# One core, mLSTM heads: first scores and key copy ahead of the last value chunk, branch B's drains ahead of the next head's low parts

## The diff under test

On PE, the function `scores` is defined ahead of the value loop, and `scores(0)` is called ahead of chunk 8 (the last one) rather than behind it. Its waits go with it. On ACT, `keys(0)` stands ahead of drain B rather than behind it. On DVE, in the second half of `xm`, each add from the fourth on moves up one place: add 3 ahead of `xm_lo`, add 4 ahead of the silu product, add 5 ahead of `xc_lo`; adds 6 and 7 stay outside. No instruction is added or removed, and no wait either.

```diff
@@ PE, head @@
+            def scores(c):
+                if c == 0:
+                    pe.wait_ge(w_colz, 1)
+                    pe.wait_ge(s_drB, b0 + 1)
+                    pe.wait_ge(s_drA, a0 + 2)
+                k0, t0, n = KEY0[c], COL0[c], CLEN[c]
+                nc.tensor.matmul(ps[:, 6 + c % 2, 0:n], kz[:, k0:k0 + CH], preq[:, t0:t0 + n], start=True, stop=True)
+                nc.tensor.transpose(ps[:, 2 + 3 * (c % 2), 0:P], kz[:, k0:k0 + CH],
+                                    small[:, S_ID:S_ID + P]).then_inc(m_s_mm, 1)
             for c in range(NCH):
                 if c == 6:
                     pe.wait_ge(s_drB, b0 + 1)
+                elif c == NCH - 1:
+                    scores(0)
...
             mm.then_inc(s_chunk, 1)
-            def scores(c):
...
-            scores(0)
             scores(1)
@@ ACT, head @@
             nc.scalar.activation(vt3[:, 0:6, 0:DV], half_v(0, 6), ACT.Copy).then_inc(s_drA, 1)
-            act.wait_ge(s_chunk, c0 + 2)
-            nc.scalar.activation(vt3[:, 6:NCH, 0:DV], half_v(3, NCH - 6), ACT.Copy).then_inc(s_drB, 1)
...
             keys(0)
+            act.wait_ge(s_chunk, c0 + 2)
+            nc.scalar.activation(vt3[:, 6:NCH, 0:DV], half_v(3, NCH - 6), ACT.Copy).then_inc(s_drB, 1)
             keys(1)
@@ DVE, xm @@
                     stt(conv1, preq[:, k:k + COLS], bp[:, cb, k:k + 1], conv1, ALU.mult, ALU.add, m_conv)
+                other(3)
                 dve.wait_ge(m_xhi, 2 * h + cb + 1)
                 tt(xm_lo[:, cb, :], preq[:, TAIL:], xm_hi[:, cb, :].bitcast(F32), ALU.subtract, m_xlo)
-                other(3)
+                other(4)
                 dve.wait_ge(m_sig, 2 * h + cb + 1)
                 tt(conv1, conv1, conv2, ALU.mult, m_silu)
...
-                other(4)
+                other(5)
                 dve.wait_ge(m_chi, 2 * h + cb + 1)
@@ DVE, head @@
-                done = 5
+                done = 6
                 xm(h + 1, c0 + 6, (a0 + 4, b0 + 4), add)
```

## The program it belongs to

```python
xm_c, conv_m_new = causal_conv(xm, conv_m, cw_m, cb_m)      # 4 taps
xm_c = jax.nn.silu(xm_c).reshape(B, S, H_ML, DH_IN)         # DH_IN = 256
xv = xm.reshape(B, S, H_ML, DH_IN)
q = jnp.einsum('bshc,hck->bshk', xm_c, wq) * (DK ** -0.5)   # DK = 128
k = jnp.einsum('bshc,hck->bshk', xm_c, wk)
v = jnp.einsum('bshc,hcv->bshv', xv, wv)                    # DV = 256
...
s = jnp.einsum('bthk,bshk->btsh', qc, kc) * w_intra         # per chunk
num = jnp.einsum('btsh,bshv->bthv', s, vc) + w_inter[..., None] * jnp.einsum('bthk,bhvk->bthv', qc, C)
den = jnp.sum(s, axis=2) + w_inter * jnp.einsum('bthk,bhk->bth', qc, n)
h = num / jnp.maximum(jnp.abs(den), jnp.exp(-m_t))[..., None]
C_new = decay[..., None, None] * C + jnp.einsum('bsh,bshv,bshk->bhvk', wk, vc, kc)
...
y_b = jax.nn.sigmoid(zm) * h_m.reshape(B, S, D_ML)
... jax.nn.sigmoid(gb) * (y_b @ wpb)                        # branch B: 2048 -> 1024
```

## Where the time went without the edit

| | |
|---|---|
| median of 3 runs | 2244.81 us |
| the profiled execution's own time | 2246.67 us |
| its span, first to last instruction | 2244.9 us |
| PE busy | 2160.8 us, 96% |
| DVE busy | 1524.6 us, 68% |
| POOL busy | 1144.8 us, 51% |
| ACT busy | 667.2 us, 30% |
| mean granted clock of TensorE | 0.986 |

### Profiler output for the unedited kernel

One profiled execution on the slowest core, in us unless ns is written; L12 is line 12 of the kernel. 1 busy time (PEld: TensorE's weight loads), 2 busy tenths in 40 slices (PEclk: granted clock), 3 DMA queues, 4 the chain that ended last, 5 costly groups with the idle time before them and its releaser, 6 DMA issues.

```text
span 2244.9 us, 37278 instructions
## 1 busy us (share of the span) xinstructions
PE 2160.8 (96%) x14230; PEld 2130.5 (95%) x14230; DVE 1524.6 (68%) x1578; ACT 667.2 (30%) x850; POOL 1144.8 (51%) x783
## 2 busy tenths in 40 slices
PE   7999999999999999999999998989999999898998
PEld 6999999999999999999999998979999999898988
DVE  6576767165757667676757546477777578989866
ACT  4443434113223232323232212232222242433322
POOL 4556555342434334243434243458777768787660
PEclk9999999999999999999999998999999999999999
DMA  3212113431211111121212124423434564433312
GB/s 123 67 58 67 57 57 103 148 95 43 76 55 52 60 47 60 47 64 43 67 45 74 37 84 131 129 80 123 153 128 144 181 199 166 148 105 126 113 61 81
DMA packets 88577, 207.53 MB, mean 92 GB/s; under 512 B 8848, under 2 KB 14096, under 8 KB 87472
## 3 DMA queue, kind: packets, MB, share of 16 engines
q1 hardware_dynamic: 62960, 132.58, 19.2%
q10 hardware_dynamic: 25536, 73.83, 9.7%
HBM read 157.03 MB, written 49.34 MB: 92 GB/s over the span
## 4 chain that ended last, share of the span: by engine, by line
PE 75%; DVE 13%; issue 5%; ACT 3%; DMA 2%; POOL 2%; DVEq 0%; SPq 0%; ACTq 0%; POOLq 0%
PE ps L809 42%; PE ps L1032 21%; PE ps L1131 3%; DVE vt L1709 2%; PE ps L930 2%; DVE acc L1712 2%; DVE form_lo L1712 2%; PE ps L958 1%; DVE tmp L1712 1%; PE ps L976 1%; PE ps L979 1%; DVE snap L1712 1%; ACT vt L1141 1%; DVE xm_lo L1712 1%; PE ps L984 1%
## 5 line engine op out<-in xcount | busy, mean ns | idle before, releaser
L687 POOL TENSOR_TENSOR w_hi<-w_raw,ones 128x512 fp32r<-128x512 f32 x218 | 264.9, 1215 | 837.3 <-PE ps L809 809.1
L809 PE MATMUL ps<-u_hi,w_hi 128*128 128x364 f32 x1560 | 348.1, 331 | 17.1 <-POOL w_lo L690 9.6
L690 POOL TENSOR_TENSOR w_lo<-w_raw,w_hi 128x512 fp32r<-128x512 f32 x218 | 348.3, 1598 | 17.1
L809 PE MATMUL ps<-u_hi,w_lo 128*128 128x364 f32 x1560 | 344.8, 329 | 0.0
L809 PE MATMUL ps<-u_lo,w_hi 128*128 128x364 f32 x1560 | 344.3, 329 | 0.0
L809 PEld LDWEIGHTS ps<-u_hi,w_hi 128*128 128x128 f32 x1560 | 271.0, 189 | 19.6 <-issue 10.6
L809 PEld LDWEIGHTS ps<-u_lo,w_hi 128*128 128x128 f32 x1560 | 271.7, 188 | 0.0
L809 PEld LDWEIGHTS ps<-u_hi,w_lo 128*128 128x128 f32 x1560 | 271.6, 188 | 0.0
L1032 PE MATMUL ps<-form_hi,hi 128*128 128x274 f32 x784 | 169.8, 299 | 27.2 <-DVE small L1712 17.0
L1032 PE MATMUL ps<-form_hi,w_hi 128*128 128x274 f32 x776 | 163.9, 292 | 6.9 <-DVE small L1712 6.5
L1032 PE MATMUL ps<-form_hi,lo 128*128 128x274 f32 x784 | 168.0, 297 | 0.0
(11 more groups left out here) (286 smaller groups left out, 4511.6 us busy)
## 6 DMA issues: line engine op xcount, KB each, us to landing
w_raw<-in_w SPq DMA_DIRECT2D x290, 256.0 KB, 2.6
stage<-hid_forms SPq DMA_DIRECT2D x42, 548.0 KB, 4.0
rstd<-in_w SPq DMA_DIRECT2D x42, 256.0 KB, 2.7
hid_forms<-acc ACTq DMA_DIRECT2D x12, 822.0 KB, 6.6
bc<-out_rows ACTq DMA_DIRECT2D x8, 1092.0 KB, 6.1
hid_forms<-stage ACTq DMA_DIRECT2D x6, 1096.0 KB, 4.4
hid_forms<-acc ACTq DMA_DIRECT2D x6, 1096.0 KB, 4.4
acc<-in_x_t SPq DMA_DIRECT2D x8, 546.0 KB, 8.3
```

What stands on the lines that cost most here:

```text
L687: nc.gpsimd.tensor_tensor(w_hi[:, c, :], w_raw[:, c, :], one, ALU.mult).then_inc(s_whi, 1)
L690: nc.gpsimd.tensor_tensor(w_lo[:, c, :], w_raw[:, c, :], w_hi[:, c, :].bitcast(F32), ALU.subtract).then_inc(s_wlo, 1)
L809: mm = nc.tensor.matmul(slots[slot][:, t, :], w, r(k)[:, t * TW:(t + 1) * TW], start=(k == 0 and n == 0), stop=(k == last_k and n == 2))
```

## Measured

About level: a run takes 0.24% less time than it did.

The changed kernel takes 2240.38 us, the median of 9 runs (2236.75 to 2243.1), against 2244.81 us, the median of 9 runs before (2243.35 to 2249.76). The two medians lie 4.4 us apart. The ratio, which is estimated from all the runs of both, is 0.9976, 95% interval 0.9968 to 0.9985: 5.4 us faster, between 3.4 and 7.2. The forecast was 6.8 us and 2238.0 us. The profiled execution took 2239.98 us with a span of 2238.2, 6.7 us under the span before.

A forecast was written before the change was run, and what follows sets the result against it. PE, busy 96% of the span, was taken to bound the kernel, so only its stops could be won. Branch B's -7.6 us and +0.8 us for scores and key copy made -6.8 us: 2238.0 us, range 2235.0 to 2241.5.

The forecast's parts named there:

- Branch B: Seven heads: moving add 3 ahead of `xm_lo` removes PE's stop at block 5, 1.09 us each, 7.6 us in all.
- The cover: Time by which adds in branch B end before PE needs them: 1.1, 0.6 and 0.6 us for adds 3, 4, 6.
- clock term: Granted clock between PE's stops in the heads read as 1.00, the upper level, so nothing was added to the sum.
- Rival (c): Branch B's stop moves on to block 6, 0.5 to 0.7 us a head return: 2241.5 to 2243 us; chance 0.10.
- rival (e): Slower: the key product waits as DVE's two-SBUF-input operations lose more turns to POOL; 2250 us; chance 0.05.
- Scores and key copy: Eight heads: the `kt` stop becomes two, 0.38 and 0.29 us; +0.1 us a head, +0.8 us in all.
- rival (b): Moving scores(0) and keys(0) costs its upper bound, +2.4 us, both waits ending 0.1 us later: 2239.6 us; chance 0.10.
- part two: The move of scores(0) and keys(0), in eight heads: +0.1 us a head, +0.8 us in all.
- the range: Whole kernel: 2235.0 to 2241.5 us.
- the narrower 2236.5 to 2239.5: Whole kernel: the span of times in us counted as the forecast itself, chance 0.64.

The follow-up runs named there:

- the first experiment: Only the order of the adds on DVE changed, against the kernel before: median 2236.88 us of 8 runs, ratio 0.9963 (0.9951 to 0.9975).
- the fourth experiment: The changed kernel, but add 5 stays behind `xc_lo`: span 2263.1 us, period 105.23 us.
- the fifth and sixth experiments: Against the changed kernel: the keys' transposes in exchanged banks, single run 2232.12 us; then instead drain B in two copies, single run 2236.69 us.
- the third experiment: The changed kernel with only add 3 moved, adds 4 and 5 where they stood before: single run 2246.1 us, period 102.47 us.

## Looking back

### Why the prediction was right, and where it was off

**Branch B.** The forecast was 1.09 us a head from start times; the first experiment measured 102.50 - 101.39 = 1.11. The idle time that the list of waits shows, 0.83, would have given 5.8 us instead of 7.8. The cover was counted to 0.2 us: add 3 1.1 us ahead of block 5 (1.10 measured), add 4 0.6 us ahead of block 6 (0.66), add 6 0.6 us ahead of the key product (0.80). One reading was wrong and cost nothing: the window of the earlier trace rows holds no stop of 0.5 us. That no clock term was needed holds all the same, as the window from 595 to 800 shows. Rival (c), a stop at block 6, is what add 3 alone brings, and rival (e) has its nearest case in the fourth experiment: with add 5 left behind, a head is 2.7 us longer than before the change.

**Scores and key copy.** That the wait for `kt` would turn into a wait for drain A and one for drain B was right, and the fifth and sixth experiments show both causes, each by taking away what made PE wait. The size was off: +0.1 us a head was predicted, +0.20 or 0.21 measured, 1.6 us in place of 0.8. The term that was mis-sized is the start of the output matmuls, put at 0.05 us behind drain B. Drain B ended at 617.20 + 0.81 = 618.01 and the matmul started at 618.15, 0.14 behind. Drain B itself started as counted, 0.32 us behind the start of chunk 8's last matmul (616.88 and 617.20), so it isn't the later drains of rival (b) that made the difference. The first score matmul did start 0.05 us behind drain A (615.80 and 615.85).

**The sum.** From the periods 7 x (1.11 - 0.20) - 0.20 = 6.2 us; predicted 6.8; the runs say 5.4 (3.4 to 7.2). The last head has the second part only. Of the 0.6 us between 6.8 and 6.2, part two takes 0.8 more than it was put at and branch B gives 0.2 more. What else parts the runs from the forecast lies within their interval, and no run here gives it a cause. The median of 2240.38 us lies inside the range, but outside the narrower 2236.5 to 2239.5 that was given 0.64, above rival (b)'s 2239.6 and just above the 2240.3 that was to count as faster; the ratio puts the gain at 0.24%, between 0.15 and 0.32.

That the two spans differ by 6.7 us, so nearly the forecast, is luck. The periods give 6.2. Head 0 gives 1.6 us more, since its first matmuls ran slower in the profile before (granted clock 0.66 from 501 to 506 us) and not in the one after (1.00 from 502 to 506 us): 605.32 - 501.15 = 104.17 us, 1.67 more than the later periods, against 603.87 - 502.17 = 101.70 us, 0.11 more. And the changed kernel's heads start 1.0 us later (502.17 against 501.15), ahead of everything that was changed. Together they make the 6.7.

### What to carry to other kernels

A list of waits shows what ended a wait last; before moving work ahead of it, list every other wait that the moved instruction carries (here a bank that had to be free) and every engine copy that it pushes back. Read what a stop costs from start times at the normal spacing, not from the idle figure, and check each thing that is delayed in exchange against the time at which it is due: here each of the three adds had to move, since the first alone only moved the stop. And where a move leaves waits for a bank, see whether the bank can be exchanged or emptied sooner: the earlier scores cost 1.6 us by the periods as they were moved, and win 6.0 with the keys' banks exchanged and drain B in two copies.

### What was not expected of the hardware

- The lower clock level came behind a stop of 2.08 us in branch B, with matmuls back to back ahead of it, and four groups then took 3.65 us instead of 1.99; it came in 6 of the 7 heads of that profile and not in head 5, with the same stop and the same instructions. The stops of 0.84 us did not do that in the windows read. The wait of about 2.57 us ahead of head 0 was followed by a first group of 1.07 us (to the next one's start) in the kernel before and of 0.60 us in the changed one, with nothing changed there. So a stop's price is not linear in its length, and it can differ from head to head and from run to run. What decides it was not tried.
- VectorE operations with two SBUF inputs and POOL's split take whole turns: `xm_lo` of branch B took 1.28, 2.13 or 2.29 us according to what POOL had begun, POOL's 32 columns 0.26 or 1.38 us, and adds out of PSUM 1.28 to 1.30 us in every kernel. The Trainium skill ("GPSIMD Engine Reference", Key points) states the contention for VectorE instructions with two SBUF inputs; the trace agrees.
- How long PE needs behind a releaser differs from place to place: 0.05 us behind drain A and behind add 3 of the kernel before, 0.14 behind drain B, 0.24 behind add 4 in the third experiment. Why was not tried.

The first group behind the wait ahead of head 0, before and after:

```profile
501.15 1.27 PE L809 MATMUL ps<-xc_hi,w_hi 128*128 128x364 f32 x3 [2.57 <-POOL w_lo L690]
```

```profile
502.17 0.76 PE L809 MATMUL ps<-xc_hi,w_hi 128*128 128x364 f32 x3 [2.57 <-POOL w_lo L690]
```
